# Expert weights with two consecutive rows per partition in a three-layer transformer kernel

## The diff under test

Each partition of an expert's piece holds two consecutive rows of the matrix in place of two rows that are 128 apart, so that a partition reads 11264 B (8192 B for down) that lie together in memory. Everything that meets these rows in a product takes the same order: the normed rows are written in it, router, gain, shift, scale and their bias are loaded or made in it, and the transposes of the hidden rows read every second column. The last block of down, which is a single one, stays as it was.

```diff
 class ExpertStream:
-            sp.dma_start(self.chunk(i), self.plan[i][2].rearrange("(k p) n -> p k n", p=P)).then_inc(...)
+            sp.dma_start(self.chunk(i), self.plan[i][2].rearrange("(p k) n -> p k n", p=P)).then_inc(...)

+def as_pairs(v):
+    return v.rearrange("(i p j) -> p i j", p=P, j=2)

 def opening(...):
-        c_landed = kit.counter("c_landed", 48)
+        c_landed = kit.counter("c_landed", 64)
-                for dst, src in (..., (ada_b[:, :], a["ada_b_2"][0])):
+                for dst, src in (..., (ada_b[:, 0:24], a["ada_b_2"][0, 0:3 * D])):
                     sp.dma_start(dst, as_columns(src)).then_inc(c_landed.sem, 16)
+                sp.dma_start(ada_b[:, 24:40].rearrange("p (i j) -> p i j", j=2), as_pairs(a["ada_b_2"][0, 3 * D:5 * D])).then_inc(c_landed.sem, 16)
-                    ins = nc.tensor.matmul(..., quarters[:, g % 2, f * P:(f + 1) * P], kit.part("sum_quarters"), start=True, stop=True)
+                    at = slice(f * P, (f + 1) * P) if c < 24 else slice(f // 2 * 2 * P + f % 2, (f // 2 + 1) * 2 * P, 2)
+                    ins = nc.tensor.matmul(..., quarters[:, g % 2, at], kit.part("sum_quarters"), start=True, stop=True)

 def second_half(...):
-        load(kit, [..., (g2[:, :], as_columns(a["norm2_g_2"][0]))])
+        load(kit, [..., (g2[:, :].rearrange("p (i j) -> p i j", j=2), as_pairs(a["norm2_g_2"][0]))])

 def mix_branches(...):
-                sp.dma_start(router[:, :, :], a["router_w_2"][0].rearrange("(k p) e -> p k e", p=P))...
+                sp.dma_start(router[:, :, :].rearrange("p (i j) e -> p i j e", j=2), a["router_w_2"][0].rearrange("(i p j) e -> p i j e", p=P, j=2))...
-                nc.vector.tensor_scalar(normed[:, t, :], x[:, t, :], ss[:, t:t + 1], None, ALU.mult)...
+                nc.vector.tensor_scalar(normed[:, t, :].rearrange("p (i j q) -> p i q j", j=2, q=P), x[:, t, :].rearrange("p (i q j) -> p i q j", j=2, q=P),
+                                        ss[:, t:t + 1], None, ALU.mult)...

 def experts(...):
-                        ins = nc.tensor.transpose(..., hid[:, f * P:(f + 1) * P], kit.ident)
+                        src = hid[:, f // 2 * 2 * P + f % 2:(f // 2 + 1) * 2 * P:2] if f < NF - 1 else hid[:, f * P:]
+                        ins = nc.tensor.transpose(..., src, kit.ident)
```

More of the change, by code:

```diff
@@ L189, in load_until @@
                 sp.wait_ge(self.used, i - self.slots + 1)
-            sp.dma_start(self.chunk(i), self.plan[i][2].rearrange("(k p) n -> p k n", p=P)).then_inc(self.landed[i % self.slots], 16)
+            sp.dma_start(self.chunk(i), self.plan[i][2].rearrange("(p k) n -> p k n", p=P)).then_inc(self.landed[i % self.slots], 16)
         self.issued = max(self.issued, end)
@@ L1347, in sync @@
             with nc.allow_non_contiguous_dma("columns of small vectors"):
-                for dst, src in ((cs[:, :, 0], a["c_2"][0]), (cs[:, :, 1], a["c_ctx_2"]), (ada_b[:, :], a["ada_b_2"][0])):
+                for dst, src in ((cs[:, :, 0], a["c_2"][0]), (cs[:, :, 1], a["c_ctx_2"]), (ada_b[:, 0:24], a["ada_b_2"][0, 0:3 * D])):
                     sp.dma_start(dst, as_columns(src)).then_inc(c_landed.sem, 16)
+                sp.dma_start(ada_b[:, 24:40].rearrange("p (i j) -> p i j", j=2), as_pairs(a["ada_b_2"][0, 3 * D:5 * D])).then_inc(c_landed.sem, 16)
                 sp.dma_start(mem[:, :, :], a["mem"][0].rearrange("(t p) d -> p t d", p=P)).then_inc(mem_landed.sem, 16)
@@ L1380, in scalar @@
         def scalar(act):
-            act.wait_ge(c_landed.sem, c_landed(48))
+            act.wait_ge(c_landed.sem, c_landed(64))
             nc.scalar.activation(cs[:, :, :], cs[:, :, :], ACT.Silu).then_inc(c_ready.sem, 1)
@@ L1450, in turn_sums @@
                     c = n0 // P + f
-                    ins = nc.tensor.matmul(kit.ps[:, 4, 256 + 2 * c:258 + 2 * c], quarters[:, g % 2, f * P:(f + 1) * P], kit.part("sum_quarters"), start=True, stop=True)
+                    at = slice(f * P, (f + 1) * P) if c < 24 else slice(f // 2 * 2 * P + f % 2, (f // 2 + 1) * 2 * P, 2)
+                    ins = nc.tensor.matmul(kit.ps[:, 4, 256 + 2 * c:258 + 2 * c], quarters[:, g % 2, at], kit.part("sum_quarters"), start=True, stop=True)
                 if g == G - 3:
@@ L2572, in second_half @@
         g2 = sb("norm2_gain", [P, KD])
-        load(kit, [(const[:, :], a["constants3"]), (g2[:, :], as_columns(a["norm2_g_2"][0]))])
+        load(kit, [(const[:, :], a["constants3"]), (g2[:, :].rearrange("p (i j) -> p i j", j=2), as_pairs(a["norm2_g_2"][0]))])
         latent_attention(kit, stream, m, a, x, s_park, h_park, y_park)
@@ L2664, in sync @@
                 sp.dma_start(normed[:, :, :], y_park).then_inc(delta_landed.sem, 16)
-                sp.dma_start(router[:, :, :], a["router_w_2"][0].rearrange("(k p) e -> p k e", p=P)).then_inc(loaded.sem, 16)
+                sp.dma_start(router[:, :, :].rearrange("p (i j) e -> p i j e", j=2), a["router_w_2"][0].rearrange("(i p j) e -> p i j e", p=P, j=2)).then_inc(loaded.sem, 16)
                 sp.dma_start(rows[:, :, :].rearrange("p i n -> p (i n)"), row_bc(rows_park[0])).then_inc(loaded.sem, 16)
@@ L2795, in vector @@
                 step(dve, nc.vector.reciprocal(ss[:, t:t + 1], ss[:, t:t + 1]))
-                nc.vector.tensor_scalar(normed[:, t, :], x[:, t, :], ss[:, t:t + 1], None, ALU.mult).then_inc(scaled.sem, 1)
+                nc.vector.tensor_scalar(normed[:, t, :].rearrange("p (i j q) -> p i q j", j=2, q=P), x[:, t, :].rearrange("p (i q j) -> p i q j", j=2, q=P),
+                                        ss[:, t:t + 1], None, ALU.mult).then_inc(scaled.sem, 1)
                 if t:
@@ L3358, in down @@
                     for f in range(f0, f1):
-                        ins = nc.tensor.transpose(kit.ps[:, g, (f - f0) * P:(f - f0 + 1) * P], hid[:, f * P:(f + 1) * P], kit.ident)
+                        src = hid[:, f // 2 * 2 * P + f % 2:(f // 2 + 1) * 2 * P:2] if f < NF - 1 else hid[:, f * P:]
+                        ins = nc.tensor.transpose(kit.ps[:, g, (f - f0) * P:(f - f0 + 1) * P], src, kit.ident)
                     ins.then_inc(hid_turned.sem, 1)
```

## The computation

```python
N_EXPERTS = 16; EC_CAPACITY = 2; EXPERT_FF = 1408

def modulate(x, g, shift, scale):
    return rms_norm_2(x, g) * (1.0 + scale) + shift

def expert_choice_moe(h, router_w, w_gate, w_up, w_down):
    b_, n_tok, d = h.shape
    cap = EC_CAPACITY * n_tok // N_EXPERTS                       # 64
    affinity = jax.nn.softmax((h @ router_w).astype(F32), axis=-1)
    gate, idx = lax.top_k(jnp.swapaxes(affinity, 1, 2), cap)
    xe = jax.vmap(lambda hb, ib: hb[ib])(h, idx)
    hid = jax.nn.silu(jnp.einsum('becd,edf->becf', xe, w_gate)) * jnp.einsum('becd,edf->becf', xe, w_up)
    ye = jnp.einsum('becf,efd->becd', hid, w_down) * gate[..., None].astype(h.dtype)
    return jax.vmap(lambda ib, yb: jnp.zeros((n_tok, d), yb.dtype).at[ib.reshape(-1)].add(yb.reshape(-1, d)))(idx, ye)

    # mod_x = silu(c) @ ada_w + ada_b, in six parts of 1024
    h2 = modulate(x_mid, norm2_g[i], mod_x[3], mod_x[4])
    x = x_mid + mod_x[5] * expert_choice_moe(h2, router_w[i], w_gate[i], w_up[i], w_down[i])
```

## Baseline

| | before |
|---|---|
| time, median of 3 runs | 3508.86 us |
| the profiled execution: its time, its span | 3507.94 us, 3506.1 us |
| busy in the span: TensorE, VectorE, ScalarE, GpSimd | 3036.8, 1249.6, 645.4, 250.2 us |
| moved by DMA in the span | 431.73 MB in 161244 packets |
| packets under 8 KB | 159893 |
| 3000 to 3100 us: TensorE busy, DMA share, rate | 90.78 us, 1.02, 413 GB/s |
| 3300 to 3400 us: TensorE busy, DMA share, rate | 86.88 us, 1.02, 412 GB/s |
| the first four scalings of the normed rows (L2796) | 754 ns each |
| the transposes of the hidden rows (L3359) | 272 ns each |

### Its profile

How to read it: one execution, slowest core, us unless ns; L and a number is a source line. 1 busy time by engine, 2 the same in 40 slices (tenths; PEclk the granted TensorE clock), 3 DMA queues, 4 the chain that set the end, 5 groups by cost and what they waited for, 6 DMA issues and landing times. The chain is left out here.

```text
span 3506.1 us, 44346 instructions
## 1 busy us (share of the span) xinstructions
PE 3036.8 (87%) x18941; PEld 1800.3 (51%) x18941; DVE 1249.6 (36%) x2383; ACT 645.4 (18%) x1427; POOL 250.2 (7%) x347
## 2 busy tenths in 40 slices
PE   5899298899887859997999996979999978889888
PEld 2344275345576335555888884446544533334443
DVE  1000753158254039932556555364101221111111
ACT  2000332101243035412211211343100200000000
POOL 0000010000010000001333430020000000000000
PEclk8899679898897969998999998989999989999999
DMA  9421000323000411100000003120422159999998
GB/s 312 147 72 54 15 1 16 90 83 87 0 1 1 142 61 48 48 11 27 3 2 2 3 2 116 42 97 1 160 87 72 71 221 413 413 413 413 413 413 351
DMA packets 161244, 431.73 MB, mean 123 GB/s; under 512 B 33006, under 2 KB 44530, under 8 KB 159893
## 3 DMA queue, kind: packets, MB, share of 16 engines
q1 hardware_dynamic: 161050, 428.90, 32.5%
HBM read 418.22 MB, written 10.66 MB: 122 GB/s over the span
## 5 line engine op out<-in xcount | busy, mean ns | idle before, releaser
L328 PE MATMUL banks<-weight_ring,rows_turned 128*128 128x512 f32 (+1 forms) x1064 | 451.0, 584 | 38.8 <-DMA weight_ring<-in_w_in 30.0
L328 PEld LDWEIGHTS banks<-weight_ring,rows_turned 128*128 128x128 f32 x1064 | 200.4, 196 | 284.9 <-issue 280.2
L2123 PE MATMUL banks<-rows_turned,weight_ring 128*128 128x256 f32 (+1 forms) x768 | 252.5, 488 | 0.8 <-PEq L463 0.5
L252 PE MATMUL banks<-weight_ring,rows_turned 128*128 128x512 f32 x512 | 221.6, 593 | 3.0 <-PE banks L252 1.8
L2123 PEld LDWEIGHTS banks<-rows_turned,weight_ring 128*128 128x128 f32 x768 | 146.9, 192 | 99.7 <-issue 84.9
L3335 PE MATMUL banks<-weight_ring,chosen_turned 128*64 128x512 f32 (+1 forms) x696 | 176.7, 561 | 16.9 <-DMA weight_ring<-in_w_up 10.9
L3335 PE MATMUL banks<-expert_weights_early,chosen_turned 128*64 128x512 f32 (+1 forms) x672 | 171.5, 564 | 11.7 <-DMA expert_weights_early<-in_w_up 9.0
L252 PEld LDWEIGHTS banks<-weight_ring,rows_turned 128*128 128x128 f32 x512 | 96.6, 190 | 128.0 <-issue 128.0
L252 PE MATMUL banks<-weight_ring,mix_turned 128*128 128x512 f32 x320 | 140.6, 601 | 8.4 <-DMA weight_ring<-in_l_w_out 7.2
L3436 DVE TENSOR_TENSOR hidden<-hidden,banks 128x512 f32<-128x512 f32 (+1 forms) x24 | 14.0, 638 | 338.6 <-PE banks L3335 338.6
L2358 PE MATMUL banks<-v_channels 64*64 64x64 f32 (+1 forms) x2880 | 119.5, 229 | 0.7
(11 more groups left out here) (551 smaller groups left out, 4639.4 us busy)
## 6 DMA issues: line engine op xcount, KB each, us to landing
weight_ring<-in_w_gate SPq DMA_DIRECT2D x29, 1408.0 KB, 17.9
weight_ring<-in_w_up SPq DMA_DIRECT2D x29, 1408.0 KB, 16.8
expert_weights_early<-in_w_gate SPq DMA_DIRECT2D x28, 1408.0 KB, 19.7
expert_weights_early<-in_w_up SPq DMA_DIRECT2D x28, 1408.0 KB, 17.9
expert_weights_early<-in_w_down SPq DMA_DIRECT2D x36, 1024.0 KB, 17.7
weight_ring<-in_w_down SPq DMA_DIRECT2D x35, 1024.0 KB, 19.0
weight_ring<-in_l_w_in SPq DMA_DIRECT2D x15, 2048.0 KB, 8.4
weight_ring<-in_w_in SPq DMA_DIRECT2D x13, 2048.0 KB, 7.8
```

The source lines that it names most:

```text
L252: ins = nc.tensor.matmul(kit.ps[0:m, u % 8, 0:cols], lhsT, rhs, start=(k0 + j == 0), stop=(k0 + j == matrix.nk - 1))
L328: ins = kit.nc.tensor.matmul(self.bank(u), lhsT, rhs, start=(k == 0), stop=(k == nk - 1))
L2123: ins = nc.tensor.matmul(kit.ps[:, bank(u), 0:n], w[:, k, f * P:(f + 1) * P], hT[:, k, h0:h0 + n], start=(k == 0), stop=(k == KD - 1))
```

## Measured

Run time stayed within half a per cent, down by 0.38%.

The changed kernel takes 3495.06 us (median of 6 runs, 3487.79 to 3496.51) against 3506.77 us before (6 runs, 3503.09 to 3509.53): ratio 0.9962, interval 0.9949 to 0.9974, so 0.26 to 0.51% faster. The forecast was 3496 us.

What follows compares the result with a forecast made beforehand. The prediction took weight transfers to bound the expert stage: longer runs save 13.7 us, less about 1 us for scalings, strided transposes and a small load, giving 3496 us, between 3489 and 3508.

Steps and rivals of the forecast that it cites:

- the small costs: Around the expert stage and start: four normed-row scalings with scattered output, strided transposes, one more small load; about 1 us together.
- What bounds the stage: Expert stage from about 2846 us: DMA engines never rest (share 1.02), TensorE waits for pieces, so saved transfer time counts.
- The cost of a run: Expert weight transfers: 27 B a ns plus about 8.5 ns per run; 423 GB/s for 11264 B, 420 for 8192 B.
- The sum: Expert stage: gate and up from 413.5 to 405.7 us, down from 225.7 to 219.8 us; 13.7 us less.
- The way to be slower: Expert transfers: long runs cut or banks less even, 405 GB/s, 13 us more, 3522 us; slower by over 0.2% 0.06.
- one more small load at the start: Kernel start: an extra small load, counted as a cost within about 1 us.

## Looking back

### Why the prediction was right

The measured outcome, 3495.06 us against 3506.77 us (ratio 0.9962, interval 0.9949 to 0.9974), has one main cause: the experts' weights, on which the last fifth of the kernel waits, move 2% faster because their contiguous runs are twice as long. The stage took 645.0 us instead of 659.8 us. With nothing but the load of the weights changed, the ratio was 0.9958 and the stage 644.6 us. That the forecast of 3496 us came within 1 us is in part luck: the interval of the difference is 9 us wide, the small costs were judged with the wrong sign (below), and the kernel before measured 3508.86 us then and 3506.77 us with more runs.

- **What bounds the stage.** The prediction said that the weight transfers do, since the DMA engines had no idle time while TensorE waited. That held: with down put into runs of 2048 B the stage took 660.2 us, 15.2 us more than with the whole change, with the work of TensorE unchanged. And after the change TensorE still waits for up weights, 25.8 us in the whole stage against 31.4 us before, so the faster transfers came through to the end in full.
- **The cost of a run.** From the rates of down (runs of 4096 B) and of gate and up (5632 B) in the kernel before, 409 and 415 GB/s, the prediction took 27 B a ns and 8.5 ns for each run, and from them 420 and 423 GB/s for the doubled runs. Measured were 419 and 424. In ns on one engine: 4096 B 160.2, 5632 B 217.1, 8192 B 312.8, 11264 B 425.1; 8.5 ns + bytes / 27 gives 160.2, 217.1, 311.9, 425.7. The first two agree by construction; the last two and the 83.4 ns measured with down in runs of 2048 B (84.4 by the formula) test it. The prediction took the down pieces as issued from 2865.64 us on; the first of them was issued at 2860.92 us, which leaves the rates as they are.

  The Trainium skill, "DMA: Bandwidth & Descriptors", "Where 436 GB/s comes from", has 16 ports of 32 B at 850 MHz, an estimate of 27.2 B a ns on each; the slope of 27.0 in this trace agrees. The same page of the Trainium skill, "Why small descriptors are slow (HBM only)", states a fixed overhead of about 3 cycles for a packet. At 850 MHz that is an estimate of 3.5 ns. The five run lengths here, less bytes / 27, leave 7.5 to 9.4 ns, where 1 GB/s more or less in one of the two rates before moves the result by 1 to 2 ns; the measurement decides.
- **The sum.** The prediction made the transfers 13.7 us shorter, 639.2 us before less 625.5 us after. With the measured rates the 171.6 MB of gate and up and the 92.3 MB of down take 171.6 MB / 424 + 92.3 MB / 419 GB/s = 625.0 us, 14.2 us less, and the stage itself shrank by 14.8 us. The median fell by 11.7 us, with an interval of 9 to 18 us.
- **The way to be slower.** The prediction allowed for 3522 us, if the engines cut long runs or if the new order of reads lowered the rate. The packets of 8 KB and more rose by exactly the 26624 that the long runs make, and the order of the reads made no difference: in the kernel before and in the changed one, both with a gap on chip between a partition's two rows and so with short runs, the stage took 654.1 and 654.8 us.
- **The step that was wrong.** The prediction charged about 1 us for the rest of the change, with "one more small load at the start" as a cost. The start became faster. The bias of the modulation vectors used to be loaded in single words; now 2048 of them come in pairs and 1024 that nothing reads are left out, and the first activation waits for this load. Timeline of ScalarE, before, then after:

```profile
8.64 0.42 ACT L1382 ACTIVATE silu_c<-silu_c 128x256 f32<-128x256 f32 x1 [6.62 <-DMA ada_bias<-in_ada_b]
```

```profile
7.28 0.42 ACT L1389 ACTIVATE silu_c<-silu_c 128x256 f32<-128x256 f32 x1 [5.26 <-DMA ada_bias<-in_ada_b]
```

  TensorE's first transposes began at 19.47 us instead of 21.41 us, and between 19.4 and 20.0 us in the three other kernels with this load, against 21.1 and 21.4 us in two without it. The costs on the other side are smaller: a scaling of the normed rows went from 754 to 1171 ns, but from the last update of the rows to the first issue of the stage it took 58.82 us in place of 58.55. The transposes of the hidden rows with a stride of two went from 285 to 301 ns in the mean, 0.1 us a pair on the chain. Together that is an estimated gain of about 1 us (1.9 less 0.3 and 0.8) instead of a loss of 1 us, less than the medians resolve: with everything but the load of the experts' pieces the ratio was 0.9993 (0.9978 to 1.0008). With that load alone it was 0.9958 (0.9944 to 0.9973).

### What to carry to other kernels

Where a stage streams with DMA engines that never rest, compare the rates of two transfers with different run lengths in its trace: two points give the cost of a run, here to 1 or 2 ns, and the rate beyond it, and with them the worth of longer runs, here 2% for a doubling from 4 or 5.5 KB. A contraction may be cut into partitions in any order, so runs of two rows cost only a reordering of the other operand, which is cheap if it is folded into writes and loads that happen anyway. Compare stages, not whole times, when the effect is below half a per cent.

### What the runs showed of the hardware that was not expected

- A gap between the two rows of a partition in on-chip memory, 32 B for gate and up and 1568 B for down, raised the rate of short runs from 415 to 418 and from 409 to 412 or 413 GB/s, whatever the order in memory, and shortened the stage by 5.7 us in the kernel before. The gap also shifts where the rooms begin (11328 B apart in place of 11264). Which of the two does it was not tried, nor whether long runs gain from it.
- A VectorE scaling of 128 x 1024 words whose output is written with neighbouring results 512 B apart took 1171 ns, contiguous 754 ns. TensorE's weight loads for the transposes of the hidden rows took 202 ns in the mean with a stride of two, 140 ns without.
